# Moving the casts of layer 1's weights out of the first two tiles, and the attention's table behind tile 6

## What was changed

The four casts ahead of tile 0 and the three under tile 1 go; all 22 casts are issued under tiles 2 to 6, five under tiles 2 and 4 (at steps 2, 6, 10, 14 and 18 of a tile's 22) and four under tiles 3, 5 and 6 (at steps 2, 7, 12 and 17); before, three stood at steps 2, 8 and 15. The load of the attention's table moves from behind tile 0 to behind tile 6. Nothing else is changed.

```diff
-            CT = max(1, NT - 2)
-
-            EARLY = 4
+            CT = max(1, NT - 3)
...
             def cast_layer1(f, jj):
-                mine = [i for i in range(EARLY, NCAST) if 1 + (i - EARLY) * CT // (NCAST - EARLY) == f]
+                mine = [i for i in range(NCAST) if 2 + i * CT // NCAST == f]
                 for n, i in enumerate(mine):
                     if 2 + n * 20 // len(mine) == jj:
                         cast_columns(i)
...
-                    if 1 <= f < NT:
+                    if 2 <= f < NT:
                         cast_layer1(f, jj)
...
             for i in range(NSLOT):
                 cast_piece(i)
-            for i in range(EARLY):
-                cast_columns(i)
...
                     if f == 0:
                         for i in range(11 + NSLOT, NPIECE0):
                             cast_piece(i)
+                    elif f == NT - 2:
                         pool.dma_start(out=etab[:, :], in_=etab_d[:, :]).then_inc(l_etab, 16)
```

## The computation

```python
for i in range(DEPTH):                       # DEPTH = 2
    hn = rms_norm(h, norm_mix[i])
    mix = pool_mixer(hn, ...) if i % 2 == 0 else swa_sink_attention(hn, ...)
    h = h + mix
    hn = rms_norm(h, norm_ffn[i])
    u = hn @ ffn_w_in[i]                     # 1024 x 5632
    c = causal_conv_width_3(u, ffn_conv_w[i]) + ffn_conv_b[i]
    a, g = c[..., :2816], c[..., 2816:]
    h = h + (a * silu(g)) @ ffn_w_out[i]     # 2816 x 1024
return rms_norm(h, norm_f)
```

## Where the time went without the edit

| What | Value |
|---|---|
| Time, median of 3 runs (lowest, highest) | 2652.08 us (2624.14, 2881.73) |
| Time of the profiled execution | 2627.1 us |
| Span of the profiled execution, slowest core | 2626.0 us |
| TensorE matmul busy | 2442.6 us (93%) |
| GpSimd's DMA queue (software), whole span | 41.42 MB, 11.7% of 16 engines |
| DMA share, 66 to 131 us / 131 to 262 us | 1.00 / 1.01 |
| DMA share, 655 to 786 us (a tile of layer 0) | 0.77 |
| DMA issues, wslot<-wbf of 1024 KB | x205, 5.9 us to landing |
| DMA issues, wbf<-wall of 1024 KB | x21, 18.6 us to landing |

### Its profile

How to read it: one execution, slowest core, us unless ns; L and a number is a source line. 1 busy time by engine, 2 the same in 40 slices (tenths; PEclk the granted TensorE clock), 3 DMA queues, 4 the chain that set the end, 5 groups by cost and what they waited for, 6 DMA issues and landing times.

```text
span 2626.0 us, 44821 instructions; the slowest of 8 cores (2610.3 to 2626.0 us)
## 1 busy us (share of the span) xinstructions
PE 2442.6 (93%) x12944; PEld 1150.0 (44%) x12944; DVE 1596.9 (61%) x2284; ACT 1384.7 (53%) x2706; POOL 983.6 (37%) x1106
## 2 busy tenths in 40 slices
PE   2778999999999999999999999999999999999997
PEld 0333444444444444444444544544544544544543
DVE  6564758576776757448448347456465465475473
ACT  3434545555555555536547546556466465465462
POOL 2341627273644533313216215324333233243151
PEclk9899999999999999999999999999999999999999
DMA  9999958687776856336236235245245245253352
GB/s 225 151 215 246 208 183 202 191 209 205 186 220 176 226 166 225 99 120 219 83 125 218 73 142 207 75 145 202 88 143 191 77 158 178 74 208 115 113 174 98
DMA packets 63019, 430.58 MB, mean 164 GB/s; under 512 B 6976, under 2 KB 6976, under 8 KB 24768
## 3 DMA queue, kind: packets, MB, share of 16 engines
q1 hardware_dynamic: 50544, 325.47, 37.6%
q0 software_dynamic: 6192, 41.42, 11.7%
q10 hardware_dynamic: 6048, 60.82, 6.3%
HBM read 418.25 MB, written 73.40 MB: 187 GB/s over the span
## 4 chain that ended last, share of the span: by engine, by line
PE 77%; DMA 10%; ACT 7%; issue 4%; DVE 2%; ACTq 0%; DVEq 0%; SPq 0%; POOL 0%; POOLq 0%
PE ps L298 40%; PE ps L336 17%; PE ps L421 5%; DMA wslot<-wbf 5%; PE ps L494 4%; PE ps L446 4%; DMA wslot<-wall 3%; ACT win L650 2%; PE ps L281 2%; ACT win L659 1%; DMA wbf<-wslot 1%; PE ps L393 1%; PE ps L462 1%; PE ps L454 1%; PE ps L354 1%
## 5 line engine op out<-in xcount | busy, mean ns | idle before, releaser
L298 PE MATMUL ps<-hn,wslot 128*128 128x512 bf16 x5632 | 1242.5, 383 | 62.6 <-DVE ta L807 21.1
L807 DVE SCALAR_TENSOR_TENSOR ta<-ps,par_s,ta 128x511 f32<-128x511 f32 (+1 forms) x1408 | 961.8, 741 | 290.6 <-ACT ulast L612 250.1
L298 PEld LDWEIGHTS ps<-hn,wslot 128*128 128x128 bf16 x5632 | 553.5, 99 | 745.7 <-issue 98.2
L607 ACT ACTIVATE ta<-ps,par_s 128x512 f32<-128x512 f32 x704 | 543.7, 778 | 476.2 <-PE ps L298 475.5
L336 PE MATMUL ps<-actb,wslot 128*128 128x512 bf16 x2816 | 666.4, 381 | 15.5 <-DVE h L813 8.8
L982 POOL TENSOR_TENSOR actb<-ta 128x512 bf16<-128x512 f32 x352 | 451.6, 1283 | 425.6 <-ACT ta L591 420.4
L336 PEld LDWEIGHTS ps<-actb,wslot 128*128 128x128 bf16 x2816 | 264.8, 98 | 343.9 <-issue 53.9
L972 POOL TENSOR_TENSOR ta<-ta,corr 128x4 f32<-128x4 f32 x308 | 101.0, 328 | 715.9 <-DVE ta L807 714.9
L559 ACT ACTIVATE sq<-h 128x512 bf16<-128x512 f32 x320 | 189.2, 623 | 247.5 <-PE ps L281 106.3
L1068 POOL TENSOR_TENSOR win<-win,etab_s 128x512 bf16<-128x512 f32 x120 | 138.8, 1157 | 339.6 <-ACT win L650 339.6
L591 ACT ACTIVATE ta<-ta 128x512 f32<-128x512 f32 x352 | 224.1, 637 | 59.5 <-POOL ta L972 49.2
(11 more groups left out here) (77 smaller groups left out, 1343.8 us busy)
## 6 DMA issues: line engine op xcount, KB each, us to landing
wslot<-wbf SPq DMA_DIRECT2D x205, 1024.0 KB, 5.9
wslot<-wbf SPq DMA_DIRECT2D x120, 704.0 KB, 4.2
wbf<-wall POOLq DMA_DIRECT2D x21, 1024.0 KB, 18.6
hmid<-h ACTq DMA_DIRECT2D x8, 2048.0 KB, 7.7
h<-hmid ACTq DMA_DIRECT2D x16, 1024.0 KB, 8.9
out<-h ACTq DMA_DIRECT2D x8, 2048.0 KB, 9.6
wslot<-wall POOLq DMA_DIRECT2D x11, 1024.0 KB, 27.5
wbf<-wslot SPq DMA_DIRECT2D x11, 1024.0 KB, 16.7
```

The costliest lines, as they stand in the source:

```text
L298: mm = pe.matmul(ps[ch % 6][:, :], wslot[s][:, kc * 512 + sub * 128: kc * 512 + sub * 128 + 128], hn[:, kc, :], start=(kc == 0), stop=(kc ...
L607: act.activation(out=TA[k % 4][:, ag, :], in_=ps[ch % 6][:, :], func=AF.Identity, bias=pc(cb_col(l, jj, ag)), scale=pc(cw_col(l, 2, jj, ag ...
L807: dve.scalar_tensor_tensor(out=TA[k % 4][:, ag, sh:512], in0=ps[ch % 6][:, 0:512 - sh], scalar=pc(cw_col(l, tap, jj, ag)), in1=TA[k % 4][: ...
```

## Measured

Slower: a run takes 1.1% more time than it did.

The changed kernel took 2655.78 us (median of 11 runs) against 2627.54 us of the kernel before (11 runs): a ratio of 1.0109, 95% interval 1.0088 to 1.013. It is slower by about 28 us. The forecast was 2608 us, 2590 to 2640. Ratios, and the ranges in the experiments, leave out runs in which half of the cores were granted a lower clock; the other runs of the kernel before fell into two groups in one of the two series behind the experiments, 2614 to 2621 us and, where two neighbouring cores took 20 to 30 us longer, 2639 to 2642 us, and the ratios hold both.

The account below looks back on a forecast made before the run. The prediction took DMA to bound the start, up to tile 1's first loads, and TensorE the later layer 0 tiles. 2626 us less 25 gained plus 7 lost gave 2608 us, 8 times in 10 between 2590 and 2640.

Parts of the forecast that it names:

- The gain at the start: Up to tile 1's first loads and its long load, where DMA sets the pace: moving casts and table gains 25 us.
- 13 for the four casts ahead of tile 0: Before tile 1: without these casts' rest sharing the engines, the weight piece issued at 87 us gives back 13 us.
- 7 for the table: At tile 1's first load, 13.1 us against a median of 5.9: moving the table's 7.4 us of work gains 7 us.
- 5 for tile 1's casts: At tile 1's load at 279 us, 24.3 us against 21.7 in tile 2: with the waits behind it, 5 us gained.
- the early casts' 30 us of DMA work: Ahead of tile 0: four casts hold 30 us of DMA work, not all on the path; 13 us come back.
- the extra cost in tiles 2 to 6: Under tiles 2 to 6: 1.4 more casts a tile lift the DMA share from 0.77 to 0.85, costing 7 us.
- The strongest way to the other side: Tiles 2 to 6: casts meeting x push one weight load per tile 12 us past slack; 2661 us, no separate chance.

## Looking back

### Why the prediction was wrong

**The gain at the start was right.** The prediction put 25 us on it: 13 for the four casts ahead of tile 0, 7 for the table, 5 for tile 1's casts. By the profiles tile 2 began 24.7 us earlier (mean of 8 cores). Taken apart in steps, the profiles gave about 11, 10 and 4 us; the table's share is the least certain, since its move alone shortened the whole time by about 3 us. The prediction let only the end of the early casts' 30 us of DMA work count, where they lengthen the piece issued at 87 us: that piece took 10.2 us instead of 27.5 without them, and 11 us came back, not 30.

**The main cause of the slower time is that the moved casts crowd the load of x (the tokens of a later tile) in tiles 2 to 6 and starve the weights there; the step that failed was to price them by a mean.** The prediction took the extra cost in tiles 2 to 6 from the DMA share of a tile: 10 us more DMA work in a tile of 124 us lifts it from 0.77 to 0.85, the engines still have room, so 7 us in all. Measured were 53 us (mean of 8 cores; 60 on the profiled core), against the 25 us gained at the start. The mean DMA share of these tiles was 0.78 to 0.80, so they never looked full; but for about 50 us around the load of x the engines were full, and there the weights got 4.56 MB in the 50 us instead of 7.46. A weight load may take about 20.7 us before TensorE waits (three pieces of 6.9 us each in the other slots). Before, the longest took 21.7 us; after, 26.2 to 36.0, once in each tile.

**That the place alone can do it is shown, up to four casts a tile.** With the casts of the kernel before left at three per tile, but moved to steps 6, 10 and 14 of the 22 steps of a tile, around the load of x at step 9, the kernel took 2672 to 2694 us, 2.3% more than before. With the same three casts at the same spacing behind that load (steps 13, 17, 21) it took as long as before (ratio 1.0017), with no wait for weights from 380 to 980 us. Moving the load of x out of the first crowd, to step 17, took back over half of the loss (2644 us). And in the changed kernel with the casts moved clear of the load of x, two tiles with four casts each took 122.6 us, no longer than before with three. In that run a third tile with four casts lost 6 us and the tiles with five lost 11 to 13, where casts two steps apart starved the weights without x; so x is the partner that made the crowd here, not the only possible one, and no run shows five casts in a tile without a loss. Nor is the crowd always enough: with steps 6, 10 and 14 one core's tile 5 took 122.3 us, its weights getting 6.56 MB in 50 us around x, after the cores had drifted apart. Whether other cores' transfers at the same time are part of the cause stays open.

**The clock was not in the sum.** On the profiled core the 60 us are 43 us of additional waits for weights and 17 us of slower matmuls: in tile 2, after gaps of 8 and 6 us, the granted clock stood at 0.50 for 5 us. Over these tiles the loss was about 1.4 times the waits (60 / 43).

**The strongest way to the other side was the one that came.** The prediction named it: the denser casts meet the load of x in each of tiles 2 to 6 and push one weight load per tile past its slack, 12 us in each, 60 us lost, 25 gained, 2661 us; 2655.78 were measured, with loads 5.5 to 15.3 us over their slack. Its mechanism was right, but it got no chance of its own, and the range, which ends at 2640 us, left it out. That its 60 us fits is in part luck: on the profiled core the waits alone were 43 us, and the rest is the clock, which it has not. What was lacking was the check of that case against a row that lay open: the same load already took 21.7 us, one over its slack, with one cast beside x. With no slack left there, a second cast of about 7.4 us of DMA work beside it was likely to show.

### What to carry to other kernels

When background transfers move, do not judge the new place by the mean DMA share of the tile; look at the longest load of the stream that must not starve, and compare its time to landing with what its buffers cover. If that load stands at its slack already, as here (21.7 us against 20.7), a further transfer beside it is likely to show in full. In such a place moving a tile's three transfers by a few steps (2.3% here) can weigh more than taking seven and the table out of the start (25 us, under 1%).

### What the runs showed that was not expected

GpSimd's casting queue takes a large part of the engines for what it delivers: 3.15 MB in 50 us at 48 to 53% of the engines, while the weights' queue moved 5.66 MB with 43.2%. Four casts two steps apart took 63.7% and left the weights 26.6%, so the engines were not shared by halves there.

The same crowd cost different tiles different amounts: with three casts at steps 6, 10 and 14 around the load of x, core 6 lost about 10 us in each of tiles 1 and 2 (134.6 and 133.0 us) and nothing in tile 5 (122.3 us). In tile 5 the same 288 packets of x took 10.9% of the engines' time in 50 us, where core 3 had 15.4% in tile 2. Why was not tried.
